# Gated linear attention rebuilt: paired decay sums in two rounded halves, masked copies, earlier memory attention

## The diff under test

The nine decay tables are applied two at a time: a matmul has 256 table columns instead of 128. The log decays and the tables are rounded fp32 (F32R), the decays as a rounded half and a rest, so each sum is two matmuls that accumulate. A level's product is copied into `at_` where an integer mask is set (`copy_predicated`), instead of being multiplied by a mask into a temporary and added; the last level computes only the quarter that is used. The decayed keys are the first table, so the states of the tiles are made beside the levels. The memory attention of this layer runs ahead of the levels, with VectorE doing its normalisation; the output projection takes its two tiles first. The per-tile outputs stay in PSUM for the norm, and GpSimd applies the norm's gain to the gates. VectorE's half of the changes follows TensorE's in the diff, and ScalarE's comes last.

```diff
--- before.py
+++ after.py
...
+MEM_FIRST = (6, 7, 0, 1, 2, 3, 4, 5)
...
-    sums, masks = [], [np.eye(P)]
+    sums, masks = [(t > i) | (i == P - 1)], [np.eye(P)]
     for lv in range(1, LEVELS + 1):
         b = 2 ** lv
         mid = i // b * b + b // 2 - 1
         late = i > mid
         sums.append(np.where(late, (t > mid) & (t <= i), (t > i) & (t <= mid)))
-        j = np.arange(P)[:, None]
-        masks.append((j // b == i // b) & (j % b < b // 2) & (i % b >= b // 2))
-    sums += [t <= i, t > i]
+        if lv < LEVELS:
+            masks.append((t // b == i // b) & (t % b < b // 2) & (i % b >= b // 2))
...
-N_SUMS, N_MASKS = LEVELS + 2, LEVELS + 1
+N_SUMS, N_MASKS = LEVELS + 2, LEVELS
+G_STEPS = LEVELS // 2 * GH + GH
+G_LAG = 2
+G_FILL = (0, 2, 4, 6, 8, 10, 12, 13)
+G_STATE = 4
...
-        normalise(plan_1, s_1)
+        pool.wait_ge(sem["gates_ready"], 1)
+        for i in range(TT):
+            gates = gg[:, i, :].rearrange("p (h d) -> p h d", d=GDV)
+            nc.gpsimd.tensor_tensor(gates, gates, row[:, ROW["onorm"]:ROW["onorm"] + GDV].unsqueeze(1)
...
-        stationary(xhi, xlo, KD, 7)
+        stationary(xhi, xlo, KD, 3)
         pe.wait_ge(sem["lr_ready"], 1)
         pe.wait_ge(sem["in_wg"], 16)
         for i in range(TT):
@@ -1094,73 +1105,175 @@
             nc.tensor.matmul(bank(t, GH * GDK), lr[0:GR, i * P:(i + 1) * P], wg[0:GR, :],
                              start=True, stop=True).then_inc(sem["acc_ready"], 1)
             t += 1
-        pe.wait_ge(sem["in_sums"], 16)
-        halves = 0
-        for lv in range(1, N_SUMS + 1):
-            if lv <= N_MASKS:
-                for hd in range(GH):
-                    open_tile(t)
-                    if lv > 1:
-                        pe.wait_ge(sem["g_ready"], GH * (lv - 2) + hd + 1)
-                    a, b = (kg, qg) if lv == 1 else (f[(lv - 1) % 2], f[(lv - 1) % 2])
+        stationary(xhi, xlo, KD, 4)
+        for hd in range(GH):
+            open_tile(t)
+            for i in range(TT):
+                w = slice(i * P, (i + 1) * P)
+                m = nc.tensor.matmul(acc[:, t % 4, w], kg[0:GDK, hd, w], qg[0:GDK, hd, w], start=True, stop=True)
+            m.then_inc(sem["acc_ready"], 1)
+            t += 1
+        def memory_scores(pair):
+            nonlocal t
+            for half in range(2):
+                for e in range(2):
+                    open_tile(t + e)
+                for i in range(2):
+                    for e in range(2):
+                        p = slice(e * MDH, (e + 1) * MDH)
+                        at = (2 * half + i) * P
+                        m = nc.tensor.matmul(acc[:, (t + e) % 4, i * MEM:(i + 1) * MEM], mq1[p, pair, at:at + P],
+                                             mkt[0][p, pair, :], start=True, stop=True)
+                        if i:
+                            m.then_inc(sem["acc_ready"], 1)
+                t += 2
...
+        def filler():
+            nonlocal halves
+            half_moving(halves % 2)
+            halves += 1
+            mark["filled", halves] = t
+        def decays(step):
+            nonlocal e_done
+            part, hd = divmod(step, GH)
+            tables = dm[:, 2 * part:min(2 * part + 2, N_SUMS), :].rearrange("p a b -> p (a b)")
+            n = tables.shape[-1]
+            tiles = S // n
+            for first in range(0, TT, tiles):
                 if e_done >= 4:
                     pe.wait_ge(sem["e_free"], e_done - 3)
-                if e_done < 4:
-                    pe.wait_ge(sem["o_free"], pairs_done)
-                for i in range(TT):
-                    m = nc.tensor.matmul(ebank[hd][0:GDK, i * P:(i + 1) * P],
-                                         la[:, i, hd * GDK:(hd + 1) * GDK], dm[:, lv - 1, :],
-                                         start=True, stop=True)
+                for i in range(tiles):
+                    o = ebank[e_done % 4][0:GDK, i * n:(i + 1) * n]
+                    a = slice(hd * GDK, (hd + 1) * GDK)
+                    nc.tensor.matmul(o, lahi[:, first + i, a], tables, start=True, stop=False)
+                    m = nc.tensor.matmul(o, lalo[:, first + i, a], tables, start=False, stop=True)
                 m.then_inc(sem["e_ready"], 1)
                 e_done += 1
-            for _ in range(2 if lv == 1 else 1):
...
+        def products(step):
+            nonlocal t
+            part, hd = divmod(step, GH)
+            for j in range(2):
+                lv, fb = 2 * part + j, f[0:GDK, hd, j, :]
+                open_tile(t)
+                pe.wait_ge(sem["g_ready"], 2 * step + j + 1)
+                for i in range(TT):
+                    if lv == 0:
+                        m = nc.tensor.transpose(acc[:, t % 4, i * GDK:(i + 1) * GDK], fb[:, i * P:(i + 1) * P],
+                                                ident[0:GDK, 0:GDK])
+                    elif lv == LEVELS:
+                        m = nc.tensor.matmul(acc[0:P // 2, t % 4, i * P // 2:(i + 1) * P // 2],
+                                             fb[:, i * P:i * P + P // 2], fb[:, i * P + P // 2:(i + 1) * P],
+                                             start=True, stop=True)
+                    else:
+                        m = nc.tensor.matmul(acc[:, t % 4, i * P:(i + 1) * P], fb[:, i * P:(i + 1) * P],
+                                             fb[:, i * P:(i + 1) * P], start=True, stop=True)
+                m.then_inc(sem["acc_ready"], 1)
+                t += 1
+            mark["pairs", step] = t
+        def additions(hd):
+            nonlocal t
+            pe.wait_ge(sem["kout_ready"], hd + 1)
+            pe.wait_ge(sem["acc_free"], mark["filled", 6])
+            for tiles in ((0, 1), (2,)):
+                open_tile(t)
+                for i in tiles:
+                    m = nc.tensor.matmul(acc[0:GDK, t % 4, i % 2 * GDV:(i % 2 + 1) * GDV],
+                                         kout[:, i, hd * GDK:(hd + 1) * GDK], vg[:, i, hd * GDV:(hd + 1) * GDV],
+                                         start=True, stop=True)
+                m.then_inc(sem["acc_ready"], 1)
+                t += 1
+        halves = 0
+        for pair in range(2):
+            memory_scores(pair)
+        filler()
+        filler()
+        pe.wait_ge(sem["rs_ready"], bc)
+        memory_turns(0)
+        filler()
+        memory_values(0)
+        memory_turns(1)
+        filler()
+        memory_values(1)
+        pe.wait_ge(sem["dm_ready"], 1)
+        pe.wait_ge(sem["la_ready"], 1)
+        pe.wait_ge(sem["mc_ready"], 8)
+        for step in range(G_STEPS):
+            decays(step)
+            if step in G_FILL:
+                filler()
+            if step >= G_LAG:
+                products(step - G_LAG)
+            if G_STATE <= step < G_STATE + GH:
+                additions(step - G_STATE)
+        for hd in range(GH):
+            decays(G_STEPS + hd)
+        for step in range(G_STEPS - G_LAG, G_STEPS):
+            products(step)
+        def gla_out(i):
+            if i < 2:
+                pe.wait_ge(sem["e_free"], e_done - 2 + 2 * i)
+            else:
+                pe.wait_ge(sem["og_free"], i - 1)
+            if i == 0:
+                pe.wait_ge(sem["acc_free"], t)
+            if i == 1:
+                pe.wait_ge(sem["g_ready"], 2 * G_STEPS + GH)
+                pe.wait_ge(sem["st_ready"], GH)
+            w = slice(i * P, (i + 1) * P)
             for hd in range(GH):
                 vcols = slice(hd * GDV, (hd + 1) * GDV)
-                w = slice(i * P, (i + 1) * P)
-                open_tile(t)
-                m = nc.tensor.matmul(bank(t, GDV), at_[:, hd, w], vg[:, i, vcols], start=True, stop=i == 0)
+                m = nc.tensor.matmul(og_bank[i][hd], at_[:, hd, w], vg[:, i, vcols], start=True, stop=i == 0)
                 if i:
-                    pe.wait_ge(sem["st_ready"], GH * (i - 1) + hd + 1)
-                    m = nc.tensor.matmul(bank(t, GDV), qg[0:GDK, hd, w], st[0:GDK, hd, :], start=False,
+                    m = nc.tensor.matmul(og_bank[i][hd], qg[0:GDK, hd, w], st[i - 1][0:GDK, vcols], start=False,
                                          stop=True)
-                m.then_inc(sem["acc_ready"], 1)
-                t += 1
-                if i < TT - 1:
-                    open_tile(t)
-                    nc.tensor.matmul(bank(t, GDV, GDK), kout[:, i, hd * GDK:(hd + 1) * GDK], vg[:, i, vcols],
-                                     start=True, stop=True).then_inc(sem["acc_ready"], 1)
-                    t += 1
+                if hd % 2:
+                    m.then_inc(sem["o_ready"], 1)
         mark["og"] = t
-        for i in range(TT):
+        def og_turn(i):
+            nonlocal t
             pe.wait_ge(sem["og_ready"], i + 1)
             for first, last in ((0, 4), (4, 6)):
                 open_tile(t)
@@ -1169,11 +1282,16 @@
                                             o_g[:, i, c * P:(c + 1) * P], ident)
                 m.then_inc(sem["acc_ready"], 1)
```

(190 more changed lines are left out.)

209 lines of the change are left out of this document (85 added, 124 removed).

## What the kernel has to compute

```python
q, k, v, g, lr, mq = split_cols(xn @ gla_w_in[i], GLA_SIZES)
log_a = jax.nn.log_sigmoid(lr @ gla_w_gate_up[i] + gla_b_gate[i]) / GLA_GATE_NORM
main = gla_mixer(q, k, v, log_a, g, gla_out_norm[i])
mo = mem_attention(mq, mem_kv)
h = h + jnp.concatenate([main, mo], axis=-1) @ w_out[i]
h = h + conv_ffn(rmsnorm(h, norm_ffn[i]), w_up[i], conv_w[i], conv_b[i], w_down[i])

def gla_mixer(q, k, v, log_a, g_out, out_norm):
    b = lax.cumsum(chunked(log_a), axis=3)
    decay = jnp.exp(jnp.where(causal[:, :, None], b[..., :, None, :] - b[..., None, :, :], -jnp.inf))
    attn = jnp.einsum('bhnid,bhnjd,bhnijd->bhnij', qc, kc, decay)
    o_intra = jnp.einsum('bhnij,bhnjv->bhniv', attn, vc)
    q_in, k_out, a_last = qc * jnp.exp(b), kc * jnp.exp(b_last - b), jnp.exp(b_last)
    # scan: o = q_in @ state; state = a_last * state + k_out^T @ v
    o = o_intra + o_inter
    return rmsnorm(o, out_norm) * jax.nn.silu(g_out)
```

## Where the time went without the edit

| quantity | value |
|---|---|
| measured, median of 3 runs | 2272.13 us (2269.91 to 2272.23) |
| the profiled execution | 2269.82 us |
| its span in the trace | 2268.0 us |
| TensorE busy | 2134.2 us, 94% |
| VectorE busy | 1210.6 us, 53% |
| ScalarE busy | 513.9 us, 23% |
| GpSimd busy | 1311.6 us, 58% |

### Its profile

One profiled execution on the slowest core, in us unless ns is written; L12 is line 12 of the kernel. 1 busy time (PEld: TensorE's weight loads), 2 busy tenths in 40 slices (PEclk: granted clock), 3 DMA queues, 4 the chain that ended last, 5 costly groups with the idle time before them and its releaser, 6 DMA issues. The chain is left out here.

```text
span 2268.0 us, 30433 instructions
## 1 busy us (share of the span) xinstructions
PE 2134.2 (94%) x10288; PEld 1719.7 (76%) x10288; DVE 1210.6 (53%) x1852; ACT 513.9 (23%) x1034; POOL 1311.6 (58%) x851
## 2 busy tenths in 40 slices
PE   6999899799999978999799999999998999999997
PEld 5887657688888866799667888888884467888885
DVE  6552557765552079358737555435636636555412
ACT  1111152222220032021322222100006732222100
POOL 5665445666667746532155666666774556666673
PEclk9999999999999989999999999999999999999998
DMA  4332263223233332211112233333330012333332
GB/s 154 93 93 92 69 82 105 84 93 98 96 94 117 104 104 93 84 38 38 38 56 92 93 96 98 98 106 102 128 123 1 1 41 90 94 101 92 102 102 74
DMA packets 55555, 196.27 MB, mean 87 GB/s; under 512 B 5955, under 2 KB 6099, under 8 KB 55220
## 3 DMA queue, kind: packets, MB, share of 16 engines
q1 hardware_dynamic: 50832, 183.00, 25.8%
q10 hardware_dynamic: 4644, 12.20, 2.6%
HBM read 189.14 MB, written 6.03 MB: 86 GB/s over the span
## 5 line engine op out<-in xcount | busy, mean ns | idle before, releaser
L686 POOL TENSOR_TENSOR wlo<-wraw,whi 128x1024 fp32r<-128x1024 f32 x341 | 843.7, 2474 | 28.4
L684 POOL TENSOR_SCALAR whi<-wraw 128x1024 fp32r<-128x1024 f32 x341 | 375.0, 1100 | 771.1 <-PE acc L753 718.9
L753 PE MATMUL acc<-xhi,whi 128*128 128x512 f32 x1808 | 721.9, 399 | 63.9 <-DVE xlo L1258 26.0
L756 PE MATMUL acc<-xhi,wlo 128*128 128x512 f32 x1808 | 713.7, 395 | 0.0
L757 PE MATMUL acc<-xlo,whi 128*128 128x512 f32 x1808 | 713.0, 394 | 0.0
L753 PEld LDWEIGHTS acc<-xhi,whi 128*128 128x128 f32 x1808 | 345.5, 191 | 148.1 <-issue 33.8
L756 PEld LDWEIGHTS acc<-xhi,wlo 128*128 128x128 f32 x1808 | 346.0, 191 | 73.0 <-issue 1.9
L757 PEld LDWEIGHTS acc<-xlo,whi 128*128 128x128 f32 x1808 | 345.1, 191 | 73.2
L753 PE MATMUL acc<-fhi,whi 128*128 128x512 f32 x528 | 205.7, 390 | 0.0
L756 PE MATMUL acc<-fhi,wlo 128*128 128x512 f32 x528 | 205.7, 390 | 0.0
L757 PE MATMUL acc<-flo,whi 128*128 128x512 f32 x528 | 205.7, 390 | 0.0
(11 more groups left out here) (340 smaller groups left out, 2541.5 us busy)
## 6 DMA issues: line engine op xcount, KB each, us to landing
wraw<-in_weights SPq DMA_DIRECT2D x341, 512.0 KB, 3.5
distances<-vr ACTq DMA_DIRECT2D x1, 3840.0 KB
toep<-distances ACTq DMA_DIRECT2D x4, 768.0 KB, 7.6
h<-in_x_t SPq DMA_DIRECT2D x4, 512.0 KB, 8.2
mem<-in_mem_t ACTq DMA_DIRECT2D x2, 1024.0 KB, 14.1
out_t<-h SPq DMA_DIRECT2D x8, 256.0 KB, 2.0
dm<-in_sums ACTq DMA_DIRECT2D x1, 576.0 KB, 9.0
p_f<-in_p_t ACTq DMA_DIRECT2D x1, 512.0 KB, 3.6
```

The source lines that it names most:

```text
L684: nc.gpsimd.tensor_scalar(whi[:, j, :], wraw[:, j % RAW, :], 1.0, 1.0, ALU.mult, ALU.mult).then_inc(sem["w_hi"], 1)
L686: nc.gpsimd.tensor_tensor(wlo[:, j, :], wraw[:, j % RAW, :], plain(whi[:, j, :]), ALU.subtract).then_inc(sem["w_split"], 1)
L753: m = nc.tensor.matmul(o, a_hi, b_hi, start=start, stop=False)
L756: nc.tensor.matmul(o, a_lo, b_hi, start=False, stop=False)
```

## Timing with the edit

Run time went down by 0.54%.

| | before | changed |
|---|---|---|
| median | 2272.13 us (2269.91 to 2272.30) | 2259.41 us (2254.87 to 2264.22, 5 runs) |
| span of the profiled execution | 2268.0 us | 2253.1 us |

The ratio of the changed kernel to the kernel before is 0.9946, 95% interval 0.9930 to 0.9962: 12 us or 0.54% faster.

A forecast was written before the change was run, and what follows sets the result against it. The prediction took TensorE and VectorE as both full in the levels and a serial chain as leaving TensorE partly idle after them. Gains of 14 us and 7 us, 21 us together, gave 2251 us, between 2239 and 2267.

The forecast's parts named there:

- TensorE and VectorE both bound the levels: Levels: TensorE and VectorE are both full and shed similar work, so the levels gain 14 us.
- TensorE's 14 us: Decay sums in the levels: about 32 us of TensorE matmuls become 14 us plus at most 4 us.
- The end: Tiles, norms and memory attention after the levels: 7 us back of 11 us idle and roughly 4 us lost to clock.
- Memory attention would fill TensorE's waits among projections: Memory attention moves from after the levels to where projections fill TensorE's waits; part of the 7 us counted back.
- The lower clock would give back some 4 us: From 1110 to 1140 us: roughly 4 us lost to the lower clock, counted with 11 us idle for 7 us back.
- The rival that the masked copy, which also reads its destination and mask, costs two passes: Levels: masked copy costs twice 691 ns, VectorE some 17 us slower, tail's waits stay: 2278 us; chance of slower 0.08.

## Looking back

### Why the kernel became faster, and by less than was forecast

The main cause of the measured gain is the cheaper work inside the levels, the paired rounded sums on TensorE and the masked copies on VectorE. With the sums back in 32 bits and the masks multiplied and added again, the changed kernel took 2270.3 us: 9.3 of the 12 us gained were lost (about 5 to 13.5 us, by the intervals of the two ratios). All that was left of the change, the new order of the work above all (memory attention ahead, states beside the levels, outputs normed from PSUM), nets the other 3.0 us (0.9 to 5.0).

- **TensorE and VectorE both bound the levels; forecast gain there 14 us, measured 9.3.** That both count was read rightly: with the sums alone put back to 32 bits the kernel lost 7.3 us, with the masks alone put back 6.1 us, with both 9.3. They do not count alike: before the change TensorE was busy for 114.66 of the levels' 119.10 us and VectorE for 91.83, and the stretch from which the forecast took both as full was among VectorE's fullest. The size was not read rightly. The forecast took TensorE's 14 us as the gain of the stage as long as VectorE sheds as much. TensorE's own saving is nearer 12 us, an estimate from the traces: nine tables at 3.41 us each before, 16 pairs of tables of one head at 0.95 us and 3.8 us for the last table, part of them at the lower clock, after. And not all of it shortens the stage: in the stretch of the levels the rounded sums save TensorE 10.0 us of busy time (81.86 us, against 91.81 in 32 bits) and the stretch 7.3 us, since TensorE then waits more. On VectorE the masked copy (737 ns) replaces 691 + 692 ns, as forecast, but its other large work did not shrink: the 28 products of q and 28 of k took 16.9 and 28.5 us, against 16.7 and 24.7 us before. Alone such a product takes 0.42 us, so all 56 would take about 23.5 us instead of 45.4; those that meet GpSimd's weight splitting end only just after GpSimd's instruction, after up to 2.6 us. The trace of the kernel before (596 and 881 ns in the mean and up to 2.62 us for one, for half the columns of the 691 ns masked multiplication) would have told it. The Trainium skill, page "SBUF — State Buffer", section "Who interferes with whom", says that a VectorE instruction with two SBUF inputs contends with a GpSimd instruction that reads SBUF, over a port pair that one of them locks, and that the order of issue decides which of them blocks; the trace agrees, with 0.42 us alone and 2.62 us beside a 2.45 us instruction of GpSimd that began 0.1 us earlier. With GpSimd's gate multiplications held back, the last products fell from as much as 2.03 us to 0.41 to 0.42 us each. No run here took GpSimd's weight splitting away, so how much of the missing 5 us is due to it stays open.
- **The end; forecast gain 7 us, measured 3.0 us for all of the change but the sums and the masks.** The end did get shorter: from the last filler (a piece of values and gates) to the output projection 51.6 us became 40.5. But the memory attention, which had been 17.5 of the 51.6 us, only moved, and the states, which left the end too, are paid in the levels: moved back behind them the kernel took 2261.4 us, which the measurement can't tell from the changed kernel (ratios to the kernel before 0.9948 and 0.9946), with levels and end together 125.4 us instead of 125.9 in the traces. And 3.4 us of what the layer gained lie at its beginning, where the forecast had no term: the 32 undecayed products of q and k took 7.1 us at a granted clock of 0.50 to 0.54 in the trace before, and 3.7 us at 1.00 in that of the changed kernel. Part of this is usually paid again: in the traces of all six experiments the projection ahead of the layer, at 1.00 in both of these traces, ran at 0.95. Why the clock differs was not tested.
- **Memory attention would fill TensorE's waits among projections: it did not.** At the end it had taken 17.5 us, part of it at a low clock. Ahead of the levels it takes 41.2 us with four fillers in the profiled execution; at the 5.8 us that a filler takes between the levels of the kernel before, that leaves about 18 us, by this estimate. In the profiles of all six experiments, none of which changes TensorE's work there, the whole first stretch (this and 3.7 us of q k products) took 47.7 to 48.8 us at a granted clock of 0.90 to 0.93, instead of 44.9 us at 1.00. So the profiled execution was a lucky one by 3 to 4 us here, and nothing was won by the move itself. That this explains the spread of the changed kernel's times (2254.9 to 2264.2 us) is likely, but other executions of it were not traced.
- **The lower clock would give back some 4 us: it stays.** Before, 10.2 us of the end ran at a granted clock of 0.50; in the changed kernel 16.4 us do. The output projection begins at it too, for 4 us, and its stretch is 1.9 us longer at a mean of 0.93 instead of 0.97.
- **What the forecast did not see: a new wait at the end of the levels.** The Silu of the gates, with two table loads, stands for 5.3 us between exponentials, and GpSimd's gate multiplications, new in the change, stretch three of VectorE's last four products from 0.42 to 1.2 to 2.0 us. With the Silu moved behind the last exponential the stretch from the last filler to the first output fell from 20.7 to 14.2 us, but the next, up to the output projection, rose from 19.8 to 24.8 us and the kernel took 2257.6 us, not distinguishable from the changed one: the gates are needed soon after, so the wait changes place. With only GpSimd's multiplications held back it took 2258.0 us. Neither of the two orders tried clearly got any of the missing gain back.
- **The rival that the masked copy, which also reads its destination and mask, costs two passes** was wrong: 737 ns against 691 ns for the masked multiplication. Its time was also added up wrongly: 17 us in the levels and 7 at the end above the forecast of 2251 us give 2275 us, not 2278.

The measured 2259.4 us lie within the forecast's range of 2239 to 2267 us, 8 us above its 2251, with both terms of its sum too large: 14 against 9.3 and 7 against at most 3.0.

### What to carry to other kernels

When two engines both bound a stage, work taken from one of them is worth its full time only until the other paces; undo the parts singly and together to see the overlap (here, from the first decay sum to the output projection, 7.7 and 6.5 us alone and 10.5 us together). Take the busy shares of the whole stage before calling its engines full: a window of 10 us showed 10.00 and 9.76 us, the whole of the levels 114.66 and 91.83 of 119.10 us. Read the mean of a group against its size before counting on an engine: a product of 256 columns that takes longer (881 ns) than one of 512 columns (691 ns) was here waiting inside its own duration. Work moved from a serial end into a full stage is not free, and a wait removed from one place has to be followed to where the same result is needed next.

### What the runs showed of the hardware

- VectorE's product of two SBUF operands of 96x256 takes 0.42 us alone and up to 2.62 us beside GpSimd. Masked copies, which read their data from PSUM, were not stretched: with GpSimd's gate multiplications held back, two of them ran wholly beside those and took 0.73 us each, and all 24 of the changed kernel lie between 0.71 and 0.76 us.
- A rounded fp32 matmul with 256 moving columns is issued every 0.12 us. The eight of one head and two tables took 0.95 us in the changed kernel; the 32 instructions of four heads and one table in 32 bits had taken 3.41 us before. So one table and head costs 0.48 us instead of 0.85.
- A change of ScalarE's table took 1.28 us each way, so one Silu of 2.77 us among exponentials cost 5.3 us.
- The same work of one stretch differed by 3 to 4 us between traced executions, with the granted clock (44.9 us at 1.00, 47.7 to 48.8 us at 0.90 to 0.93).
